# Differential attention woven with the second query group and the output projection

**Profiler page.** One profiled execution on the slowest core, in us unless ns is written; L12 is line 12 of the kernel. 1 busy time (PEld: TensorE's weight loads), 2 busy tenths in 40 slices (PEclk: granted clock), 3 DMA queues, 4 the chain that ended last, 5 costly groups with the idle time before them and its releaser, 6 DMA issues.

```text
span 1527.4 us, 17343 instructions
## 1 busy us (share of the span) xinstructions
PE 1410.1 (92%) x6508; PEld 1150.4 (75%) x6508; DVE 837.1 (55%) x956; ACT 683.8 (45%) x868; POOL 49.5 (3%) x95
## 2 busy tenths in 40 slices
PE   5999999589999999999966899999999968999997
PEld 4888878478888787888854678887787647778886
DVE  4455565664555655545658554556667165655553
ACT  4344454343444544443455444345663164354442
POOL 1000010010000100000010000000000000000000
PEclk9999999799999999999997999999999977999999
DMA  7555646155556455555530255565643311455550
GB/s 257 166 191 187 213 157 227 35 163 176 190 180 233 146 185 165 184 184 192 210 138 1 83 184 186 191 209 166 221 165 123 128 56 56 165 188 172 191 179 28
DMA packets 160157, 247.10 MB, mean 162 GB/s; under 512 B 9006, under 2 KB 104424, under 8 KB 160104
## 3 DMA queue, kind: packets, MB, share of 16 engines
q1 hardware_dynamic: 159824, 246.28, 48.5%
q10 hardware_dynamic: 280, 0.10, 0.0%
HBM read 245.30 MB, written 1.05 MB: 161 GB/s over the span
## 4 chain that ended last, share of the span: by engine, by line
PE 83%; DVE 8%; ACT 5%; issue 2%; POOL 1%; DMA 0%; ACTq 0%; POOLq 0%; DVEq 0%
PE GU L484 15%; PE GU L486 15%; PE GU L485 15%; PE DD L484 10%; PE DD L486 10%; PE DD L485 10%; DVE wlo L1453 2%; ACT whi L1052 2%; PE TB L520 2%; PE TB L654 2%; ACT xh L1064 1%; DVE xl L1468 1%; PE DD L895 1%; DVE sm L1691 1%; ACT junk L1072 1%
## 5 line engine op out<-in xcount | busy, mean ns | idle before, releaser
L1453 DVE TENSOR_TENSOR wlo<-raw,whi 128x2048 fp32r<-128x2048 f32 (+1 forms) x226 | 512.9, 2282 | 273.1 <-ACT whi L1052 273.1
L1052 ACT ACTIVATE whi<-raw 128x2048 fp32r<-128x2048 f32 (+1 forms) x226 | 429.1, 1909 | 172.5 <-PE DD L486 169.9
L484 PE MATMUL GU<-whi,xh 128*128 128x512 f32 (+1 forms) x1088 | 435.4, 400 | 23.5 <-DVE hid L1566 11.5
L485 PE MATMUL GU<-wlo,xh 128*128 128x512 f32 (+1 forms) x1088 | 427.2, 393 | 0.0
L486 PE MATMUL GU<-whi,xl 128*128 128x512 f32 (+1 forms) x1088 | 427.2, 393 | 0.0
L484 PEld LDWEIGHTS GU<-whi,xh 128*128 128x128 f32 x1088 | 207.5, 191 | 71.9 <-issue 17.6
L486 PEld LDWEIGHTS GU<-whi,xl 128*128 128x128 f32 x1088 | 207.3, 191 | 44.2
L485 PEld LDWEIGHTS GU<-wlo,xh 128*128 128x128 f32 x1088 | 207.6, 191 | 40.4
L484 PE MATMUL DD<-whi,hth 128*128 128x512 f32 x480 | 188.4, 393 | 0.0
L486 PE MATMUL DD<-whi,htl 128*128 128x512 f32 x480 | 186.9, 389 | 0.0
L485 PE MATMUL DD<-wlo,hth 128*128 128x512 f32 x480 | 186.8, 389 | 0.0
(11 more groups left out here) (253 smaller groups left out, 963.2 us busy)
## 6 DMA issues: line engine op xcount, KB each, us to landing
raw<-in_w_ffn_gate SPq DMA_DIRECT2D x88, 512.0 KB, 4.0
raw<-in_w_ffn_up SPq DMA_DIRECT2D x88, 512.0 KB, 4.9
raw<-in_w_ffn_down SPq DMA_DIRECT2D x88, 512.0 KB, 4.3
raw<-in_w_ff SPq DMA_DIRECT2D x64, 512.0 KB, 4.3
raw<-in_w_in SPq DMA_DIRECT2D x40, 512.0 KB, 4.6
raw<-in_w_conv_in SPq DMA_DIRECT2D x24, 512.0 KB, 4.9
raw<-in_w_kv SPq DMA_DIRECT2D x16, 512.0 KB, 4.8
raw<-in_w_conv_out SPq DMA_DIRECT2D x8, 512.0 KB, 4.7
```

The source lines that it names most:

```text
L484: pe.matmul(dst, h, w_h, start=start, stop=False)
L485: pe.matmul(dst, h, w_l, start=False, stop=False)
L1052: nc.scalar.activation(whi[s][:, 0:size], raw[s][:, 0:size], ACT.Copy).then_inc(hi_done[s], 1)
L1453: nc.vector.tensor_tensor(wlo[s][:, 0:size], raw[s][:, 0:size], whi[s][:, 0:size].bitcast(F32), ALU.subtract).then_inc(lo_done[s], 1)
```

**Old kernel.**

| what | value |
|---|---|
| time, median of 3 runs (lowest to highest) | 1531.5 us (1531.38 to 1532.52) |
| the profiled execution, its time / its span | 1529.18 us / 1527.4 us |
| PE busy | 1410.1 us (92%) |
| DVE busy | 837.1 us (55%) |
| ACT busy | 683.8 us (45%) |
| mean granted TensorE clock | 0.962 |

**Task.**

```python
def diff_attention(h, k, v, w_q, lq1, lk1, lq2, lk2, g_subln, w_o, lambda_init):
    b, s, _ = h.shape
    q = (h @ w_q).reshape(b, s, N_HEADS, 2, HEAD_DIM) * (HEAD_DIM ** -0.5)
    ...
    def block(args):
        qb, i = args
        scores = jnp.einsum("bqhcd,bkhcd->bhcqk", qb, k).astype(f32)
        ...
        p = jax.nn.softmax(jnp.where(causal, scores, -jnp.inf), axis=-1)
        a = p[:, :, 0] - lam * p[:, :, 1]
        return jnp.einsum("bhqk,bkhe->bqhe", a.astype(v.dtype), v)
    ...
    o = rms_norm(o, g_subln) * (1.0 - lambda_init)
    return o.reshape(b, s, D_MODEL) @ w_o
```

**Patch.**

- TensorE starts the heads 0 to 3 between the k blocks of the second query group, which now goes into DD banks 0 and 1 (`q_blocks`), and the output projection's k blocks are placed between the heads 4 to 7 (`o_blocks`). Scores alternate between DD banks 2 and 3 and the two GU banks. Values and the probabilities' transposes share the two TB banks with all other transposes, in the fixed order of `BANK0` and `BANK1`.
- The mask is put into the score banks by a matmul of an identity by the mask (128x128 by 128x384, twice for a head); the score matmuls add to it. VectorE's mask addition is gone: it takes the negated maxima from PSUM, and ScalarE takes the exponentials from PSUM.
- The combination is no longer scaled by 1/den of the first map on its way; it is two scalar_tensor_tensor passes, and ScalarE scales by that 1/den when it copies the head's result out of PSUM.
- Squares, norm, transposes and the split of the heads' results go by pairs of heads (four steps) in place of halves (two), between the other work of the heads.

Of the diff the removed bodies of the three attention functions are left out, as they stand above; so are the semaphore counts of the later mixers, which now start at 0 and not at 8.

```diff
@@ -330,6 +330,24 @@
         a_ready, pv_ready, pv_used = sem("a_ready"), sem("pv_ready"), sem("pv_used")
         oss_ready, ro_ready, o_ready = sem("oss_ready"), sem("ro_ready"), sem("o_ready")
         gsub_ready = sem("gsub_ready")
+        hflat = hth[:, :, :].rearrange("p k n -> p (k n)")
+        ident_r, mask_r = hflat[:, 0:P], hflat[:, P:4 * P]
+        rden8 = small[:, 0:32].rearrange("p (h c q) -> p h c q", h=8, c=2)
+        ats_ready, atm_ready, ate_done, mask_ready = sem("ats_ready"), sem("atm_ready"), sem("ate_done"), sem("mask_ready")
+        BANK0 = ["q0", "T0", "T1", "q2", "T2", "T3", "o0", "T4", "T5", "T6", "o2", "T7"]
+        BANK1 = ["q1", "V0", "q3", "V1", "V2", "V3", "V4", "o1", "V5", "V6", "V7", "o3"]
+        def turn(base, name):
+            bank = 0 if name in BANK0 else 1
+            return base[bank] + (BANK0, BANK1)[bank].index(name) + 1
+        def score_banks(h):
+            return DD[:, 2:4, :] if h % 2 == 0 else GU[:, :, :]
...
             def pe_attention():
...
+                base = list(n.t)
+                q0, q1 = ent[n.next:n.next + 2]
+                es = [ent[n.next + 2:n.next + 4], ent[n.next + 4:n.next + 6]]
+                n.next += 6
+                def q_block(k, t):
+                    e, ts = (q0, q1)[k // 4], slice(t * P, (t + 1) * P)
+                    if k == 0:
+                        pe.wait_ge(d_used[t], n.d)
+                    if k % 4 == 0 and t == 0:
+                        pe.wait_ge(lo_done[e.slot], e.raw_before + 1)
+                    wh, wl = view(whi[e.slot], e), view(wlo[e.slot], e)
+                    mm = mm3(DD[:, t, :], xh[:, k, ts], xl[:, k, ts], wh[:, k % 4, :], wl[:, k % 4, :],
+                             start=(k == 0), stop=(k == 7))
+                    if k == 7 and t == 0:
+                        mm.then_inc(d_ready, 1)
+                    if k % 4 == 3 and t == 1:
+                        mm.then_inc(used[e.slot], 1)
+                def q_blocks(lo_k, hi_k):
+                    for k in range(lo_k, hi_k):
+                        for t in range(TT):
+                            q_block(k, t)
+                def o_blocks(nn, t, ks):
+                    ts = slice(t * P, (t + 1) * P)
+                    for k in ks:
+                        e = es[k // 4][nn]
+                        pe.wait_ge(lo_done[e.slot], e.raw_before + 1)
+                        wh, wl = view(whi[e.slot], e), view(wlo[e.slot], e)
+                        mm = mm3(DD[:, 2 * t + nn, :], xh[:, k, ts], xl[:, k, ts], wh[:, k % 4, :], wl[:, k % 4, :],
+                                 start=(k == 0), stop=(k == 7))
+                        if t == 1 and k % 4 == 3:
+                            mm.then_inc(used[e.slot], 1)
+                    return mm
+                def scores(h):
+                    if h >= 2:
+                        pe.wait_ge(ate_done, h - 1)
+                    banks = score_banks(h)
+                    for c in range(2):
+                        pe.matmul(banks[:, c, 0:3 * P], ident_r, mask_r, start=True, stop=False, skip_group_check=True)
+                    for c in range(2):
+                        cs = slice(64 * c, 64 * c + 64)
+                        for qi in range(TT):
+                            mm = pe.matmul(banks[:, c, keys(qi)], qT[cs, h, qi * P:(qi + 1) * P],
+                                           kT[cs, h, 0:(qi + 1) * P], start=False, stop=True, skip_group_check=True)
+                    mm.then_inc(ats_ready, 1)
+                def probs_t(h):
+                    pe.wait_ge(a_ready, h + 1)
+                    bank_transposes(0, [(j * P, psc[:, h % 2, j * P:(j + 1) * P]) for j in range(3)])
+                def values(h):
+                    b, hs = h % 2, slice(h * P, (h + 1) * P)
+                    pe.wait_ge(t_used[0], turn(base, f"T{h}"))
+                    pe.wait_ge(t_used[1], n.t[1])
+                    pe.matmul(TB[:, 1, 0:P], at[:, b, 0:P], vtok[:, 0, hs], start=True, stop=True)
+                    pe.matmul(TB[:, 1, P:2 * P], at[:, b, P:2 * P], vtok[:, 0, hs], start=True, stop=False)
+                    pe.matmul(TB[:, 1, P:2 * P], at[:, b, 2 * P:3 * P], vtok[:, 1, hs], start=False, stop=True)\
+                        .then_inc(t_ready[1], 1)
+                    n.t[1] += 1
+                def o_fill(b):
+                    pe.wait_ge(o_ready, b + 1)
+                    fill(otok, b)
+                def o_split(b):
+                    pe.wait_ge(t_used[b % 2], turn(base, f"o{b}"))
+                q_blocks(0, 2)
+                for t in range(TT):
+                    pe.wait_ge(gu_used[t], n.gu)
+                fill(ktok, 0)
+                fill(ktok, 1)
+                q_blocks(2, 3)
+                pe.wait_ge(t_used[0], turn(base, "q0"))
+                pe.wait_ge(mask_ready, 1)
+                scores(0)
+                q_blocks(3, 4)
+                scores(1)
+                q_blocks(4, 5)
+                pe.wait_ge(t_used[1], turn(base, "q1"))
+                scores(2)
+                q_blocks(5, 6)
+                probs_t(0)
+                q_blocks(6, 7)
+                values(0)
+                scores(3)
+                q_blocks(7, 8)
+                n.d += 1
+                probs_t(1)
+                for t in range(TT):
+                    pe.wait_ge(d_used[t], n.d)
+                fill(ktok, 3)
+                fill(ktok, 2)
+                values(1)
+                pe.wait_ge(t_used[0], turn(base, "q2"))
+                scores(4)
+                probs_t(2)
+                scores(5)
+                values(2)
+                probs_t(3)
+                values(3)
+                scores(6)
+                o_fill(0)
+                probs_t(4)
+                o_split(0)
+                o_blocks(0, 0, (0, 1))
+                values(4)
+                o_blocks(1, 0, (0, 1))
+                scores(7)
+                o_fill(1)
+                probs_t(5)
+                o_split(1)
+                o_blocks(0, 0, (2, 3))
+                values(5)
+                o_blocks(1, 0, (2, 3))
+                probs_t(6)
+                pe.wait_ge(ate_done, 7)
+                o_blocks(0, 1, (0, 1))
+                values(6)
+                o_fill(2)
+                o_blocks(1, 1, (0, 1))
+                probs_t(7)
+                o_split(2)
+                o_blocks(0, 0, (4, 5))
+                values(7)
+                o_blocks(1, 0, (4, 5))
+                o_blocks(0, 1, (2, 3))
+                o_fill(3)
+                o_blocks(1, 1, (2, 3))
+                o_split(3)
+                o_blocks(0, 0, (6, 7))
+                o_blocks(1, 0, (6, 7)).then_inc(d_ready, 1)
+                n.d += 1
+                n.x += 1
+                o_blocks(0, 1, (4, 5, 6, 7))
+                o_blocks(1, 1, (4, 5))
+                x_bank(0, 0)
+                x_bank(0, 1)
+                o_blocks(1, 1, (6, 7))
...
@@ -1015,23 +1155,7 @@
             last_group_by_rows()
             ffn("ffn2")
             head()
-            group("d")
-            wait_results()
-            prep(ktok)
-            wait_xt()
             pe_attention()
-            pe.wait_ge(o_ready, 1)
-            fill(otok, 0)
-            fill(otok, 1)
-
-            def rest_of_otok():
-                pe.wait_ge(o_ready, 2)
-                fill(otok, 2)
-                fill(otok, 3)
-                wait_xt()
-
-            wait_xt()
-            full_to_dd(rest_of_otok)
             ffn("ffn3")
             pe_mixers()
             ffn("ff")
...
             def act_attention():
+                base = list(n.t)
+                def q_copy(b):
+                    act.wait_ge(t_ready[0], turn(base, f"q{b}"))
+                    nc.scalar.activation(qT[:, 2 * b:2 * b + 2, :].rearrange("p k n -> p (k n)"), TB[:, 0, :],
+                                         ACT.Copy).then_inc(t_used[0], 1)
+                def exps(h):
+                    b, banks = h % 2, score_banks(h)
+                    if h >= 2:
+                        act.wait_ge(a_ready, h - 1)
+                    act.wait_ge(atm_ready, h + 1)
+                    for c in range(2):
+                        for qi in range(TT):
+                            e = nc.scalar.activation(sm[:, b, c, keys(qi)], banks[:, c, keys(qi)], ACT.Exp,
+                                                     bias=nmx[:, b, c, qi:qi + 1], accum_out=den[:, b, c, qi:qi + 1])
+                    e.then_inc(ate_done, 1)
+                def probs(h):
+                    act.wait_ge(t_ready[0], turn(base, f"T{h}"))
+                    if h >= 2:
+                        act.wait_ge(t_ready[1], turn(base, f"V{h - 2}"))
+                    nc.scalar.activation(at[:, h % 2, 0:3 * P], TB[:, 0, 0:3 * P], ACT.Copy).then_inc(t_used[0], 1)
+                def result(h):
+                    act.wait_ge(t_ready[1], turn(base, f"V{h}"))
+                    for t in range(TT):
```

(183 more changed lines are left out.)

18 lines of the change are left out of this document (removed).

**Forecast.** TensorE paces the whole kernel, but VectorE the heads in the changed stage. The stage ending at about 841 in place of 864.94 us gives 24 us, less 2 us taken back: 1531.5 less 22 is 1509.5 us, between 1501 and 1519 us.

**Outcome.** Faster: a run takes 1.1% less time than it did.

| | before | after |
|---|---|---|
| time, median (lowest to highest) | 1531.44 us (1531.21 to 1532.52) | 1515.52 us (1514.33 to 1516.44) |
| ratio to before, 95% interval | | 0.9892 (0.9873 to 0.9912) |
| profiled execution, its time / its span | 1529.18 / 1527.4 us | 1514.33 / 1512.6 us |

The change makes the kernel 15.9 us faster. A fourth execution of the changed kernel took 2861.68 us: it is counted in its median (1514.60 us without it), and not in its lowest and highest time or in the ratio.

A forecast was written before the change was run, and what follows sets the result against it.

The forecast's parts named there:

- What bounds the stage: Second query group to projection's end: heads run at VectorE's pace, 3.94 us each; some 57 us of matmuls stand against 92 us.
- The pace of the woven heads: Eight heads woven with TensorE's blocks: 5 us for a head, so 40 us from about 781 us.
- The tail behind the last head: After the eight heads: 11 us until the last pair is normalised, transposed and split.
- TensorE's 5.44 us wait for this split: In the output projection: the 5.44 us wait for a weight's split goes too, counted inside the stage's sum.
- The matmuls behind it: Behind the last pair's split: 9 us of matmuls, so the stage ends at about 841 us in place of 864.94.
- What comes back behind the stage: After the projection: 2 us taken back for a next norm less hidden and stretches staying at half clock.
- The way to the other side: Heads wait for TensorE's blocks and VectorE, 9 us each: 40 us more against 33 us hidden, 1539 us; slower: chance 0.03.

**Why the prediction was right, and which terms were mis-sized.**

**The main cause.** The kernel became 15.9 us faster (1531.44 to 1515.52 us) because TensorE's idle time between the second query group and the end of the projection (the stage) fell from 31.6 to 15.0 us, while its clock there rose from 0.82 to 0.95. Two halves of the change did this in nearly equal parts. With the new arithmetic alone, in the old order, the kernel took 1524.74 us beside 1532.29 of before; with the new order alone, and the old arithmetic, 1525.13 us. TensorE's idle time in the stage fell by 9.5 us with the first and by 8.8 us with the second, and by 16.5 us with both. The granted clock there was 0.86 and 0.83 with one half and 0.95 with both, and TensorE's busy time was about 8 us less than the halves' changes add up to. This second part is read from one profile of each of four kernels; no run held the clock fixed, and the times don't confirm it, as 7.5 and 7.2 us for the halves add up to nearly the 15.9 us. Within the new order, the projection's place among the heads 4 to 7 carries some 3 us: with it put behind the heads the kernel took 1518.28 us, in an interval that overlaps that of the changed kernel.

**What bounds the stage: right.** The prediction said that the heads ran at VectorE's pace of 3.94 us, and that some 57 us of matmuls stood against 92 us. TensorE was busy for 59.96 us of the new stage. With the new arithmetic in the old order, a head took 2.5 us, and ScalarE's exponentials led the chain of waits.

**The pace of the woven heads: 5 us forecast, 5.6 measured.** From VectorE's first maxima (779.55 us) to its last combination (824.62) it was 45.1 us for eight heads, not 40. The larger part of the miss lies in one wait of 4.97 us. TensorE could not transpose head 4's probabilities, since the transpose bank was held by the results of the first pair of heads, and VectorE released it, by forming their low part, only after 4 us of work for later heads. With that one call moved forward the wait was 1.98 us, and the eight heads took 42.4 us. The rest is the split of a 128x2048 weight: its 2.28 us stand in VectorE's order ahead of the last head's combination. With the split put behind the third pair's norm as well, the eight heads took 40.2 us. The forecast counted work on each engine and did not lay the program orders side by side.

**The tail behind the last head: 11 us forecast, 14.9 measured** (824.62 to 839.51 us). The third pair's norm, transposes and low part stand in front of the transposes of the last head's probabilities, which began at 827.72 us, 3.1 us into the tail. The last weight's split, which the forecast believed to be hidden, is in it too. VectorE makes it ahead of the last pair's squares (L1918), though ScalarE had the last head's result (L1399) ready at 831.1 us:

```profile
830.47 0.61 ACT L1399 ACTIVATE proj<-TB,small 128x128 f32<-128x128 f32 x2
...
830.60 2.29 DVE L1632 TENSOR_TENSOR wlo<-raw,whi 128x2048 fp32r<-128x2048 f32 x1 [3.02 <-ACT whi L1176]
832.81 0.68 DVE L1918 TENSOR_TENSOR tmp<-proj 128x512 f32<-128x512 f32 x1
```

That is 1.7 us, and TensorE's 5.44 us wait for this split became one of 2.64 us and didn't go. No run took either out, and the tail got no shorter in any: it was 15.8 to 15.9 us with the first pair's low part formed earlier, with the split ahead of the last combination made later, and with both.

**A small operation of GpSimd that took 2.16 us.** In the third pair's norm GpSimd's first operation took 2.16 us, not 0.19, while VectorE made a split of 128x2048; with that split put behind the norm it took 0.20 us. It cost nothing by itself: GpSimd's norm was ready at 824.63 us, and VectorE, which had the same split ahead of it, could not use it before 824.62. The 1.3 us that the moved split gave back needed VectorE free as well. The Trainium skill, page "SBUF — State Buffer", section "Who interferes with whom", says that a VectorE instruction with two SBUF inputs contends with a GpSimd instruction that reads SBUF, that the ports which the two share are an exclusive lock, and that issue order decides who blocks; this trace agrees, as VectorE's pass began at 821.20 us and GpSimd's operation at 821.38, and took 2.16 us against 0.19 to 0.20.

**The matmuls behind it: 9 us forecast, 7.0 measured** (839.5 to 846.5 us), and the heads began 1.5 us earlier than forecast (779.55, not 781). The pace, the tail, these matmuls and the start together put the end of the stage at 846.5 in place of 841 us.

**What comes back behind the stage: 2 us forecast, 3.6 measured.** The forecast took them for a norm less hidden and for stretches at half clock. The next norm was hidden no worse: from the first transpose of x to the next feed-forward step's hidden values it was 18.75 us before and 18.76 after. But TensorE then restarted at half clock. These are the window of the changed kernel, and that of the kernel with the split behind the third pair's norm at the same place:

```profile
866.00:872.00 6.00, 5.60 (x13) 4.46 (x14) 2.43 (x2) 1.32 (x1) 0.00 (x0) 0.50 0.68 213
```

```profile
866.00:872.00 6.00, 5.06 (x22) 4.23 (x23) 2.97 (x3) 1.87 (x2) 0.00 (x0) 1.00 0.69 223
```

From these hidden values to the next transposes of x, at the end of that feed-forward block, the first needed 175.1 us, the second 172.5 us, as the kernel before did. The other 1 us of the 3.6 stands behind that block, where the changed kernel took 472.3 us and the kernel before 471.3; its cause stays open.

**The way to the other side** was that each head waits for TensorE's blocks too and takes 9 us, so that the kernel gets slower. Waits of this kind were there, but a head took 5.6 us, not 9.

**The sum.** 24 us of the stage less 2 us were forecast, 1509.5 us; 17.8 us less 3.6 us, and 0.6 us from a stage that began earlier, make the 14.8 us between the spans of the two profiled executions. The measured 1515.52 us lie in the range of 1501 to 1519 us, 6 us above its likeliest value. With two calls of VectorE in another order, the first pair's low part earlier and a weight's split later, the kernel took 1507.74 us.

**What to carry to other kernels.**

When engines with fixed program orders are woven together, count the work for each engine first, but then walk the orders side by side at each shared buffer: the call that frees a buffer belongs as soon as its input is ready, ahead of work for later stages. Taking work off the engine that paces a stage, and hiding another engine's work under it, are two different gains, and each needs a run of its own before one of them gets the credit. Put a long pass behind the short operations that another engine waits for, and look for GpSimd's small operations beside long two-input passes of VectorE (2.16 us in place of 0.19 here).

**What the runs showed of the hardware.**

- A GpSimd operation over 128x4 elements took 0.19 to 0.20 us without such a pass beside it and 2.16 us while VectorE subtracted 128x2048 from 128x2048 in SBUF, in each of the four woven kernels that had the two side by side. In the changed kernel both ended at about 823.5 us. A long idle time before it made no difference: it took 0.20 us after 17.24 us.
- A mask of 128x384 can be laid into PSUM by a matmul for 0.17 us at full clock (0.35 us for the two of a head in the chain of waits), and plain f32 score matmuls add onto it. VectorE's addition of the same mask took 0.96 us for a head in the kernel before.
- At the same place, after the same 3.4 us wait, TensorE restarted at full clock in one profile (1.00) and at half in another (0.50), which cost 2.6 us over the next block (over the 10 us from the restart the clock was 1.00 and 0.72). Four executions of the kernel with the split moved lay 6.3 us apart (1507.80 to 1514.10 us); how much of that is the clock isn't shown, but a gain of one or two us can't be read from one time.
